# First layer by input tile, and modulation columns as accumulating VectorE passes

### What is the reference?

```python
mod = c @ mod_w[layer] + mod_b[layer]            # 6 shift/scale/gate rows per layer, 2 more for K/V
sh1, sc1, g1, sh2, sc2, g2 = jnp.split(mod, 6, axis=-1)
h = _modulate(_rmsnorm(x, norm_g[layer, 0]), sh1, sc1)
...
uv = jax.nn.gelu(h @ w_in, approximate=False)    # (1024, 1024) @ (1024, 4096)
u, v = jnp.split(uv, 2, axis=-1)
v = _rmsnorm(v, v_norm_g)
...
z = jnp.einsum("gts,bnsgc->bntgc", w_causal, v) + b_s.T[None, None, :, :, None]
return (u * z) @ w_out
...
y = jnp.square(jax.nn.relu(h @ mlp_w_up[layer])) @ mlp_w_down[layer]
```

### What does the change do?

The modulation weights are stored with outputs on partitions, and c is broadcast over the partitions and kept in two PSUM banks (CROW). One VectorE scalar_tensor_tensor per column group multiplies and sums into MODA. The GpSimd products and the TensorE columns are gone. The first norm's 16 groups come in four sets of four, each ahead of the two input tiles that need them. TensorE runs the first four weight tiles for four chunks in four banks, input tile by input tile, with 512 columns a matmul. ScalarE squares V and accumulates its sums. The last two V tile pairs are done four chunks at a time, so that the first chunks' norm and spatial cut can be made before V ends.

```diff
--- before.py
+++ after.py
...
-        MODACC = small("MODACC", 2 * P)
+        MODA = small("MODA", MODS)
+        VSS = at("VSS", [P, NCHUNK, W // P // 2], F32, co[0])
+        co[0] += 256
...
+        COLS = PS[:, 5, 0:KT]
+        CROW = PS[:, 6:8, :]
+        VJUNK = PS[:, 4, :]
...
-            dve.wait_ge(sem["mod_mul"], (j + 1).v)
-            dve.wait_ge(sem["mod_mm"], (j + MOD_FIRST - 1).v)
-            dve.tensor_reduce(MODACC[:, (j % 2) * P:(j % 2 + 1) * P], MODRAW[:].rearrange("p k c -> p c k"),
-                              AX.X, ALU.add).then_inc(sem["mod_red"], 1)
-
-        def mod_mm(pe, j):
-
+            dve.wait_ge(sem["mod_in"], ((j + 1) * 16).v)
             m = j + MOD_FIRST
-            pe.wait_ge(sem["mod_red"], (m + 1).v)
-            pe.matmul(PS[:, 6, bass.ds(m.v, 1)], MODACC[:, (j % 2) * P:(j % 2 + 1) * P], ONES[:, 0:1],
-                      start=True, stop=True).then_inc(sem["mod_mm"], 1)
+            dve.scalar_tensor_tensor(MODRAW[:], MODRAW[:], 1.0, flat(CROW), ALU.mult, ALU.mult,
+                                     accum_out=MODA[:, bass.ds(m.v, 1)]).then_inc(sem["mod_red"], 1)
...
+            sp.dma_start(MODRAW[:], crow).then_inc(sem["crow_in"], 16)
+            for a in range(4):
+                sp.dma_start(X[:, 2 * a:2 * a + 2, :], xT[:, 2 * a:2 * a + 2, :]).then_inc(sem[f"x_in{a}"], 16)
+
+            def load_m0(g):
+                for b, m in enumerate((SH1A + 2 * g, SC1A + 2 * g)):
+                    sp.dma_start(MOD0[:, g, 2 * b:2 * b + 2, :], modw[m:m + 2].rearrange("m p k -> p m k")
+                                 ).then_inc(sem[f"m0_in{g}"], 16)
+
             load_m0(0)
-            sp.dma_start(X[:, 0:4, :], xT[:, 0:4, :]).then_inc(sem["xa_in"], 16)
-            load_m0(1)
-            sp.dma_start(X[:, 4:8, :], xT[:, 4:8, :]).then_inc(sem["xb_in"], 16)
-            for a in range(2, 5):
-                load_m0(a)
-            load_raw(sp, Count(0))
-            load_raw(sp, Count(1))
-            for a in range(5, 8):
-                load_m0(a)
+            for n in range(4):
+                load_raw(sp, Count(n))
+            for g in range(1, 4):
+                load_m0(g)
+            load_raw(sp, Count(4))
...
+            act.activation(CROW, MODRAW[:].rearrange("p (h t) -> p h t", h=2), ACT.Copy).then_inc(sem["crow_ok"], 1)
...
+            def v_gelu(n, u, chunk, col, wide=False):
+                cols = (4 if wide else 2) * P
                 act.wait_ge(sem["acc_full"], (u + U_V + 1).v)
-                act.activation(V[:, (chunk + 4) % 8, bass.ds((n * P).v, 2 * P)], acc(u % 2)[:, 0, 0:2 * P],
-                               ACT.Gelu).then_inc(sem["v_gelu"], 1)
-
-            for u, (pair, chunk) in enumerate(HALVED):
-                if u < 8:
-                    hi_piece(0, 8 + u)
-                v_gelu(Count(T_V + 2 * pair), Count(u), chunk)
-                if u in (12, 14):
-                    cut_hi(act, Count(T_V + 4 + (u == 14)))
+                v = V[:, (chunk + 4) % 8, bass.ds((n * P).v, cols)]
+                src = PS[:, chunk, :] if wide else acc(u % 2)[:, 0, 0:2 * P]
+                act.activation(v, src, ACT.Gelu).then_inc(sem["v_gelu"], 1)
+                act.wait_ge(sem["v_gelu"], (u + 3).v)
+                act.activation(VJUNK[:, 0:cols], v, ACT.Square, accum_out=VSS[:, chunk, col]).then_inc(sem["v_sq"], 1)
+
+            for chunk in range(4):
+                v_gelu(Count(T_V), Count(chunk), chunk, slice(0, 1), True)
...
+            for u, (pair, chunk) in enumerate(LAST_V):
+                if u == 1:
+                    cut_hi(act, Count(T_U - 1))
+                v_gelu(Count(T_V + 2 * pair), Count(U_SP - 16 + u), chunk, slice(pair, pair + 1))
+                if u == 9:
+                    v_root(0)
+                if u == 11:
+                    sp_cut(0)
+                if u in (12, 14):
+                    cut_hi(act, Count(T_U + (u == 14)))
             sp_cut(1)
+            v_root(1)
+            cut_hi(act, Count(T_U + 2))
...
+            def mod_first(g):
+                k = 2 * g
+                sh_sc = lambda t: t[:, 0:MOD_FIRST].rearrange("p (a k) -> p a k", a=2)[:, :, k:k + 2]
+                if g == 0:
+                    dve.wait_ge(sem["crow_ok"], 1)
+                dve.wait_ge(sem[f"m0_in{g}"], 32)
+                for m in range(4):
+                    col = (SH1A, SC1A)[m // 2] + k + m % 2
+                    dve.scalar_tensor_tensor(MOD0[:, g, m, :], MOD0[:, g, m, :], 1.0, flat(CROW), ALU.mult, ALU.mult,
+                                             accum_out=MODA[:, col:col + 1]).then_inc(sem["m0_sum"], 1)
+                dve.wait_ge(sem["m0_sum"], 4 * g + 4)
+                dve.tensor_tensor(sh_sc(MODV), sh_sc(MODA), sh_sc(MODB), ALU.add).then_inc(sem["mod_vec"], 1)
+                dve.wait_ge(sem["mod_vec"], 2 * g + 1)
+                dve.scalar_tensor_tensor(GS[:, k:k + 2], MODV[:, SC1A + k:SC1A + k + 2], 1.0, NG[:, k:k + 2],
+                                         ALU.add, ALU.mult).then_inc(sem["mod_vec"], 1)
+                dve.wait_ge(sem["mod_vec"], 2 * g + 2)
...
+            for q in range(1, 8):
+                add_squares(0, q, total(0, 0))
             dve.wait_ge(sem["ident_ok"], 2)
-            mod_first(0)
-            add_squares(0, 1, total(0, 0))
-            mod_first(2)
-            add_squares(0, 2, total(0, 0))
-            add_squares(0, 3, total(0, 0))
-            mod_first(4)
-            add_squares(0, 4, total(0, 0))
-            add_squares(0, 5, total(0, 0))
-            mod_first(6)
-            add_squares(0, 6, total(0, 0))
-            add_squares(0, 7, total(0, 0))
-            mod_first(8)
             inverse(0, 0)
             inverse(0, 1)
-            mod_first(10)
             cut_lo(dve, Count(0))
-            mod_first(12)
-            mod_first(15)
+            mod_first(0)
+            dve.wait_ge(sem["rs_full"], 2)
+            scale_piece(0, 0)
+            scale_piece(0, 1)
             cut_lo(dve, Count(1))
-
-            vec = [0]
+            lo_piece(0, 0)
+            cut_lo(dve, Count(2))
+            cut_lo(dve, Count(3))
+            lo_piece(0, 1)
+            for g in range(1, 4):
+                mod_first(g)
+                pieces(0, 2 * g, 2 * g + 2)
+            pieces(0, 8, 16)
...
-            def v_rest(n, u, chunk, pair):
-                cols = bass.ds((n * P).v, 2 * P)
-                v, sq = V[:, (chunk + 4) % 8, cols], VSQ[:, chunk % 2, :]
-                dve.wait_ge(sem["v_gelu"], (u + 3).v)
-                dve.tensor_tensor(sq, v, v, ALU.mult).then_inc(sem["v_sq"], 1)
+            def v_gain(n, u, chunk, wide=False):
+                cols = bass.ds((n * P).v, (4 if wide else 2) * P)
+                v = V[:, (chunk + 4) % 8, cols]
                 dve.wait_ge(sem["v_sq"], (u + 1).v)
                 dve.tensor_tensor(v, v, GBC[:, cols], ALU.mult).then_inc(sem["v_gain"], 1)
-                dve.tensor_reduce(VSS[:, chunk, bass.ds(pair.v, 1)], sq, AX.X, ALU.add).then_inc(sem["v_ss"], 1)
-
-            for u, (pair, chunk) in enumerate(HALVED):
-                v_rest(Count(T_V + 2 * pair), Count(u), chunk, Count(pair))
-                if u in (5, 7, 9, 11):
-                    mod_reduce(dve, Count((u - 5) // 2))
-                if u in (13, 15):
-                    cut_lo(dve, Count(T_V + 4 + (u == 15)))
+
+            for chunk in range(4):
+                v_gain(Count(T_V), Count(chunk), chunk, True)
+            for u, (pair, chunk) in enumerate(SECOND):
+                v_gain(Count(T_V + 2 * pair), Count(4 + u), chunk)
+                if u < 4:
+                    mod_reduce(dve, Count(u))
+                if u in (5, 7):
+                    cut_lo(dve, Count(T_V + 4 + (u == 7)))
             cut_lo(dve, Count(T_V + 6))
-            with dve.Fori(0, 3) as i:
+            dve.wait_ge(sem["ws_hi"], 1)
+            dve.tensor_tensor(WS_LO[:], WS_RAW[:], WS_HI[:].bitcast(F32), ALU.subtract).then_inc(sem["ws_lo"], 1)
+            with dve.Fori(0, 2) as i:
                 for j in range(2):
                     n = Count(T_V + 4 + 2 * j, 4, i)
                     cut_lo(dve, n + AHEAD)
                     for chunk in range(NCHUNK):
-                        v_rest(n, Count(16 + 8 * j + chunk, 16, i), chunk, Count(2 + j, 2, i))
+                        v_gain(n, Count(12 + 8 * j + chunk, 16, i), chunk)
                         if chunk in (2, 5):
                             mod_reduce(dve, n - T_V + (chunk == 5))
                     cut_lo(dve, n + AHEAD + 1)
-            dve.wait_ge(sem["v_gain"], 8 * NCHUNK)
-            dve.wait_ge(sem["v_ss"], 8 * NCHUNK)
-            dve.tensor_reduce(SS[:], VSS[:], AX.X, ALU.add).then_inc(sem["v_ss"], 1)
-            dve.wait_ge(sem["ws_hi"], 1)
-            dve.tensor_tensor(WS_LO[:], WS_RAW[:], WS_HI[:].bitcast(F32), ALU.subtract).then_inc(sem["ws_lo"], 1)
-            mod_vectors(MOD_FIRST, MOD_FIRST + 8, (), MOD_FIRST + T_U)
```

(186 more changed lines are left out.)

120 lines of the change are left out of this document (40 added, 80 removed).

### What does the profiler show before the change?

One profiled execution on the slowest core, in us unless ns is written; L12 is line 12 of the kernel. 1 busy time (PEld: TensorE's weight loads), 2 busy tenths in 40 slices (PEclk: granted clock), 3 DMA queues, 4 the chain that ended last, 5 costly groups with the idle time before them and its releaser, 6 DMA issues.

```text
span 2836.5 us, 36668 instructions
## 1 busy us (share of the span) xinstructions
PE 2748.1 (97%) x14480; PEld 2337.4 (82%) x14480; DVE 1425.0 (50%) x1517; ACT 732.9 (26%) x976; POOL 345.7 (12%) x245
## 2 busy tenths in 40 slices
PE   7798999999999999999999998999999999999999
PEld 6798899787888888888889887777788888888887
DVE  7666644555655445553452453888635333333332
ACT  3123422112311111121121243555423112111210
POOL 2111011111011111110000000555300000000000
PEclk8899999999999999999999998999999999999999
DMA  5222222222132222321133245555302111111111
GB/s 224 90 89 82 105 89 89 89 82 75 57 100 95 91 97 90 104 89 55 42 110 99 97 139 165 122 127 128 108 27 66 47 52 44 52 44 52 45 52 67
DMA packets 84923, 246.52 MB, mean 87 GB/s; under 512 B 8016, under 2 KB 32592, under 8 KB 81872
## 3 DMA queue, kind: packets, MB, share of 16 engines
q1 hardware_dynamic: 84816, 244.96, 27.0%
HBM read 215.57 MB, written 29.36 MB: 86 GB/s over the span
## 4 chain that ended last, share of the span: by engine, by line
PE 72%; issue 23%; DVE 2%; DMA 1%; ACT 1%; POOL 0%; SPq 0%; POOLq 0%; DVEq 0%; ACTq 0%
PE PS L1440 20%; PE PS L1441 19%; PE PS L1442 19%; PE PS L1781 4%; PE PS L1769 2%; PE PS L1748 1%; PE PS L1745 1%; PE PS L1544 1%; PE PS L1701 1%; PE PS L1545 1%; PE PS L1546 1%; DMA MOD<-in_modw 1%; DVE H_LO L980 0%; DVE TN L973 0%; PE PS L1453 0%
## 5 line engine op out<-in xcount | busy, mean ns | idle before, releaser
L1440 PE MATMUL PS<-H_HI,W_HI 128*128 128x512 f32 x1280 | 504.0, 394 | 3.6 <-DVE H_LO L980 3.1
L1442 PE MATMUL PS<-H_HI,W_LO 128*128 128x512 f32 x1280 | 498.5, 389 | 0.0
L1441 PE MATMUL PS<-H_LO,W_HI 128*128 128x512 f32 x1280 | 498.4, 389 | 0.0
L1117 DVE SCALAR_TENSOR_TENSOR X<-PS,MODV,X 128x1024 f32<-128x1024 f32 x148 | 190.0, 1284 | 442.8 <-PE PS L1442 442.6
L1440 PE MATMUL PS<-HID_HI,W_HI 128*128 128x512 f32 x1024 | 401.1, 392 | 0.0
L1441 PE MATMUL PS<-HID_LO,W_HI 128*128 128x512 f32 x1024 | 398.7, 389 | 0.0
L1442 PE MATMUL PS<-HID_HI,W_LO 128*128 128x512 f32 x1024 | 398.4, 389 | 0.0
L1544 PE MATMUL PS<-W_HI,H_HI 128*128 128x256 f32 x1280 | 371.6, 290 | 19.6 <-DVE H_LO L980 11.5
L335 ACT ACTIVATE W_HI<-RAW 128x1024 fp32r<-128x1024 f32 x208 | 216.8, 1053 | 652.9 <-PE PS L1442 558.4
L1545 PE MATMUL PS<-W_HI,H_LO 128*128 128x256 f32 x1280 | 366.8, 287 | 0.0
L1546 PE MATMUL PS<-W_LO,H_HI 128*128 128x256 f32 x1280 | 366.7, 286 | 0.0
(11 more groups left out here) (141 smaller groups left out, 3576.1 us busy)
## 6 DMA issues: line engine op xcount, KB each, us to landing
RAW<-in_wt SPq DMA_DIRECT2D x208, 512.0 KB, 3.3
MODRAW<-in_modw SPq DMA_DIRECT2D x96, 512.0 KB, 3.8
QK<-qk_scratch SPq DMA_DIRECT2D x16, 768.0 KB, 6.3
MOD<-in_modw SPq DMA_DIRECT2D x8, 1024.0 KB, 19.4
qk_scratch<-KOUTA SPq DMA_DIRECT2D x16, 512.0 KB, 5.4
qk_scratch<-KOUTB SPq DMA_DIRECT2D x16, 512.0 KB, 4.8
QK<-qk_scratch SPq DMA_DIRECT2D x16, 512.0 KB, 8.1
VH<-v_scratch SPq DMA_DIRECT2D x16, 512.0 KB, 7.9
```

What stands on the lines that cost most here:

```text
L1117: dve.scalar_tensor_tensor(X[:, k, :], flat(acc(u % 2)), MODV[:, gate + k:gate + k + 1], X[:, k, :], ALU.mult, ALU.add).then_inc(sem["acc_ ...
L1440: pe.matmul(dst, w_hi, m_hi, start=first, stop=False)
L1441: pe.matmul(dst, w_hi, m_lo, start=False, stop=False)
L1442: return pe.matmul(dst, w_lo, m_hi, start=False, stop=last)
```

### How long did it take before?

| what | value |
|---|---|
| median of three runs | 2839.02 us (2838.99 to 2842.4) |
| the profiled execution | 2838.21 us, span 2836.5 us |
| busy share of PE, DVE, ACT, POOL | 97%, 50%, 26%, 12% |
| 0 to 20 us and 20 to 40 us: DMA | 326 and 387 GB/s |
| 50 to 60 us and 60 to 80 us: granted PE clock | 0.62 and 0.76 |
| 112 to 124 us: PE busy, granted clock | 0.97 of 12 us, 0.58 |
| 270 to 280 us: PE busy, DVE busy | 3.73 and 8.64 of 10 us |
| 280 to 300 us: PE busy, DVE busy | 16.70 and 19.61 of 20 us |

### What was expected?

TensorE was taken to set the end nearly everywhere, with VectorE limiting the first layer and spatial product. Gains of 24 (start), 13 (columns) and 3 us (spatial product) summed to 40 us less, 2799 us, range 2784 to 2817.

### Did it help?

Change in run time: -1.6%.

The changed kernel took 2793.18 us (median, 2790.99 to 2794.42) where the kernel before took 2839.27 us beside it: ratio 0.9835, 95% interval 0.9821 to 0.985, 46 us faster. The profiled executions differ by 2836.5 - 2789.1 = 47.4 us of span.

The account below looks back on a forecast made before the run.

Parts of the forecast that it names:

- The first stretch: Kernel start to regular V units: first V matmul at about 38 us, last weight pieces near 76, regular units near 102.
- The later columns: 88 more modulation columns in the regular stages: two cost TensorE 0.50 us, at most 22 us; 12 to 15 us counted.
- The regular V units: V units behind the first sixteen: begin near 102 us, about 24 us earlier than 126.37.
- The spatial product: Stage behind V: the 6.9 us wait goes, VectorE limits at 37 us, two cuts move ahead; 3 us gained.
- The way to slower: First layer ends after 126 us, gates' columns late, if passes take several times 1380 ns and clock falls: about 2850 us; chance 0.03.

### Why the prediction came out near, and where its steps missed

The forecast was 40 us less, 2799 us; 46 us were measured. The first stretch went as forecast, step by step. The later columns were sized too small, and a loss behind the attention was not counted.

**Main cause.** The modulation columns no longer pass through TensorE and no longer stand ahead of VectorE's weight cuts. In the kernel before each column was a transfer, a GpSimd product, a VectorE reduction and a TensorE matmul. With four columns left out of its first sixteen V units, the kernel before alone took 2825.01 us, 14 us less, its wait ahead of the regular V units falling from 14.8 to 2.15 us. With the 96 one-column matmuls put back into the changed kernel, its trace is 20.1 us later when the shared values begin. Together these are some 34 of the 53.7 us that the changed kernel had gained by then, if the two effects add. The work that moved from VectorE to ScalarE (the squares of V) was not tested alone.

**The regular V units (those behind the first sixteen) at about 102 us, 24 us earlier: right, 103.09 us and 23.3 us, by the path laid out.** The first V matmul came at 38.39 us (38 forecast); VectorE then needed 7.9 us for each two input tiles (8.5 forecast); the second eight units began at 75.01 us (VectorE's last pieces had been put near 76); and the wait for weight cuts behind them was 2.69 us ("a few us"). What the forecast did not name is why the kernel before was so late. Of the 71 us between its first V matmul and its regular units it explained 46 us by the units and left 25 without a cause. The wait of 14.8 us for the column chain is most of them; without the four columns in it the regular units of the kernel before began 11.9 us earlier. The early first matmul is the smaller part: when all sixteen columns were made first, the first matmul came at 53.52 us, close to the 55.43 us before the change, and the regular units still at 104.07 us, one microsecond later than in the changed kernel. The early matmul only fed TensorE while it waited for VectorE's pieces: three of the first layer's waits for pieces stand in the timeline, 0.41, 2.21 and 2.16 us. Running the first layer (the first four weight tiles) by input tile gave some 4.5 us: with the loop over chunks outside, the second eight units began at 81.9 us in place of 75.01 and the regular ones at 107.77. No run isolates the rest of the 23.3 us.

**The later columns, 13 us: the mechanism right, the size about half.** From the regular V units to the first store of the shared values, the stretches without the spatial product gained 25.8 us: 2.8 in V, 1.7 in U, 21.4 in the first MLP, and a loss of 0.1 in the mixer's output projection. The forecast priced two columns at 0.50 us and assumed that much of it hides between units (it counted 88 columns; the trace of the kernel before has 92 behind the first four). Nothing hides where TensorE is the limit: put back, a column cost 0.28 us in the first MLP, 14.6 us in all. Where TensorE has idle time it costs less: the sixteen of the U projection cost 1.8 us, and the twelve in the mixer's output projection, where TensorE stood idle for 10 of 159 us, nothing. Beyond that, the first MLP gained 21.4 - 14.6 = 6.8 us. The trace of the kernel before has two waits there, 2.19 us for a column and 2.00 us for the norm's sum of squares, which VectorE made behind another column's reduction. Behind each of them the granted clock fell (0.69 from 682 to 687 us and 0.79 from 692 to 700 us, between the levels of 1.2 and 2.4 GHz), and some eight matmuls started every 0.43 us in place of 0.23. After the change both waits are gone and the clock is 1.00. The two waits and about 1.6 us of slower matmuls behind each make 7.4 us, an estimate from these rows, close to the 6.8. No run put those waits back, since the shorter chain was never late, so the 6.8 us are read from the traces and not isolated.

**The spatial product, 3 us: right in kind, a little small.** VectorE limits the stretch in both kernels: it was busy for 19.61 of 20 us from 280 to 300 us before and for 27.93 of 29 us from 250 to 279 us after. From V's last gelu to the last bias addition it took 40.4 us before and 35.8 us after, 4.6 us less. With the first cut put behind V again, the last addition came 3.8 us later. The first wait did not go altogether: 1.7 of the 6.9 us stayed.

**The way to slower: did not occur.** The forecast saw the kernel end slower if the summing pass took several times its price and TensorE's clock fell while it starved, and some 10 us of the gain lost if only the clock fell. A pass that multiplies and sums took 1.21 us and 0.08 us for reading the sum, and such passes started every 1.14 us, less than the 1.38 us assumed. The granted clock was 1.00 from 38 to 60 us, 0.83 from 60 to 70 us and 0.66 from 70 to 80 us, so it fell in part; the regular units still began at 103.09 us.

**What the forecast left out: the loss behind the attention.** The stretch behind the attention's last score, with the second MLP in it, became 5.2 us longer with the MLP's own program unchanged. TensorE stopped twice there. The waits of the kernel after, behind 1975 us, and its timeline at the first stop:

```profile
PE PS L1473 <- issue: 4.5, 2, 2.4
PE PS L1472 <- DVE H_LO L985: 1.6, 1, 1.6
```

```profile
2300.66 0.44 PE L1472 MATMUL PS<-H_HI,W_HI 128*128 128x512 f32 x1
2303.47 0.19 PEld L1473 LDWEIGHTS PS<-H_LO,W_HI 128*128 128x128 f32 x1 [2.68 <-issue]
2303.48 0.50 PE L1473 MATMUL PS<-H_LO,W_HI 128*128 128x512 f32 x1 [2.37 <-issue]
```

The input changes from HID to H just there, where the loop has jumped back to its start. With sixteen small matmuls put ahead of the attention, which move the loop's code, both stops were gone and the stretch took 806.6 us as before the change; with the columns' matmuls put back they were gone too. Three other variants, which reached this section up to 4.1 us later but with as many TensorE matmuls, kept them. So it is a cost of where the shorter program happened to put the loop. A further 1.2 us, lost between the first store of the values and the last score, stays open.

**How near is luck.** By the first store of the shared values the kernel had gained 53.7 us where the forecast's terms make 40; then it lost 6.4 us that the forecast did not count. Two misses of opposite sign bring 46 us near to 40.

### What carries over to other kernels?

Price a small step of the limiting engine at its full slot wherever that engine has no idle time, and look in the trace for the chain in which it stands: a four-column chain ahead of weight cuts in VectorE's order cost more here (11.9 us at the regular V units) than a first matmul that came 15 us late (1 us there). An earlier start is worth only what the slowest producer up to the next stage leaves of it. When a stretch that nobody edited gets longer, look for stops at its loops' jumps too.

### What did the hardware show that was not expected?

A jump back to the start of the second MLP's loop on TensorE cost nothing in the kernel before, in the changed kernel with the columns' matmuls put back and in the one with sixteen matmuls ahead of the attention; in the changed kernel and three variants with as many TensorE matmuls it cost 2.0 to 2.8 us, each time one matmul behind the loop's start. The transfers of the changed kernel from 2300 to 2305 us show instructions being fetched beside the stop:

```profile
q8 instruction: 2, 0.03, 2.9%
```

Around the same jump of the three kernels without the stop, no instruction transfer is in the trace. In the three variants the granted clock fell behind the first stop too (to 0.57 from 2308 to 2312 us in the one with all sixteen columns first), and the stretch behind the last score took 813.0 to 815.9 us in place of the changed kernel's 811.8.

The Trainium skill (Runtime: NRT & Kernel Launch, Instruction fetch mechanics) says that a taken branch whose target is not among the pages at hand must wait for a fetch of it; the trace agrees, with stops of 2.37 and 2.14 us in the two jumps, and the moved loop shows that they can be had or avoided by place alone.

The sixteen one-column matmuls ahead of the attention took 5.97 us, 373 ns each, where the columns put back into the busy first MLP cost 280 ns each at a granted clock of 1.00: TensorE had stood 3.44 us just before, and the granted clock was 0.68 from 1699 to 1702 us and 0.50, the lower level, from 1702 to 1704.8 us.
